# Search rounds begun ahead of their jobs, and attention masks made by GpSimd, in a two-layer decoder kernel

**Profiler page.** One profiled execution on the slowest core, in us unless ns is written; L12 is line 12 of the kernel. 1 busy time (PEld: TensorE's weight loads), 2 busy tenths in 40 slices (PEclk: granted clock), 3 DMA queues, 4 the chain that ended last, 5 costly groups with the idle time before them and its releaser, 6 DMA issues.

```text
span 1301.4 us, 19384 instructions
## 1 busy us (share of the span) xinstructions
PE 1272.3 (98%) x6746; PEld 1090.5 (84%) x6746; DVE 809.1 (62%) x1598; ACT 595.3 (46%) x1173; POOL 501.2 (39%) x679
## 2 busy tenths in 40 slices
PE   9999999999999999999999999999699999999997
PEld 8888889999998888888888888887589998888885
DVE  7444545555556546546888899668787777344233
ACT  8422145455455224213445766674566664124222
POOL 1641045554546533334500533320356657432200
PEclk9999999999999999999999999999799999999999
DMA  6232432111102432232321333322222202431122
GB/s 210 76 113 82 133 103 81 50 58 50 57 33 80 131 98 79 87 86 82 113 56 59 98 106 101 118 65 81 89 82 83 74 30 85 131 113 37 53 65 89
DMA packets 94638, 111.16 MB, mean 85 GB/s; under 512 B 10192, under 2 KB 56528, under 8 KB 94544
## 3 DMA queue, kind: packets, MB, share of 16 engines
q1 hardware_dynamic: 94544, 109.92, 27.5%
HBM read 78.96 MB, written 27.79 MB: 82 GB/s over the span
## 4 chain that ended last, share of the span: by engine, by line
PE 88%; DVE 6%; ACT 4%; issue 1%; POOL 0%; POOLq 0%; DVEq 0%; ACTq 0%
PE psum L2041 25%; PE psum L2042 25%; PE psum L2043 25%; PE psum L2279 5%; PE psum L2263 3%; ACT psum L1536 3%; PE psum L2247 2%; DVE act_lo L1649 2%; PE psum L2105 1%; DVE p L1789 1%; DVE cs L1976 1%; PE psum L2189 1%; PE psum L2087 1%; ACT act_hi L1439 1%; PE psum L2062 0%
## 5 line engine op out<-in xcount | busy, mean ns | idle before, releaser
L2041 PE MATMUL psum<-act_hi,ring_lo 128*128 128x512 f32 x640 | 251.8, 393 | 1.4 <-DVE act_lo L1649 0.7
L2042 PE MATMUL psum<-act_lo,ring_hi 128*128 128x512 f32 x640 | 249.3, 390 | 0.0
L2043 PE MATMUL psum<-act_hi,ring_hi 128*128 128x512 f32 x640 | 249.3, 390 | 0.0
L1390 POOL CAST ring_hi<-raw 128x512 fp32r<-128x512 f32 x120 | 80.8, 673 | 377.6 <-DMA raw<-in_dsa_w_in 172.7
L2041 PE MATMUL psum<-ring_hi,act_lo 128*128 128x512 f32 x432 | 169.7, 393 | 0.0
L2042 PE MATMUL psum<-ring_lo,act_hi 128*128 128x512 f32 x432 | 168.7, 390 | 0.0
L2043 PE MATMUL psum<-ring_hi,act_hi 128*128 128x512 f32 x432 | 168.6, 390 | 0.0
L1393 POOL TENSOR_TENSOR ring_lo<-raw,ring_hi 128x512 fp32r<-128x512 f32 x120 | 161.5, 1346 | 9.7
L1649 DVE TENSOR_TENSOR act_lo<-psum,act_hi 128x512 fp32r<-128x512 f32 (+2 forms) x228 | 125.0, 574 | 59.7 <-ACT act_hi L1439 33.1
L2041 PEld LDWEIGHTS psum<-act_hi,ring_lo 128*128 128x128 f32 x640 | 120.3, 188 | 27.4 <-DVE act_lo L1649 1.6
L2043 PEld LDWEIGHTS psum<-act_hi,ring_hi 128*128 128x128 f32 x640 | 120.3, 188 | 25.3
(11 more groups left out here) (313 smaller groups left out, 2546.5 us busy)
## 6 DMA issues: line engine op xcount, KB each, us to landing
raw<-in_dsa_w_in SPq DMA_DIRECT2D x48, 256.0 KB, 3.1
gz<-z_scratch SPq DMA_DIRECT2D x16, 512.0 KB, 3.5
raw<-in_ple_w_gate SPq DMA_DIRECT2D x32, 256.0 KB, 3.1
raw<-in_mla_w_in SPq DMA_DIRECT2D x19, 256.0 KB, 3.0
xr<-in_x_t SPq DMA_DIRECT2D x16, 256.0 KB, 6.6
z_scratch<-gz SPq DMA_DIRECT2D x16, 256.0 KB, 2.0
raw<-in_mla_w_out SPq DMA_DIRECT2D x16, 256.0 KB, 3.6
p<-in_x_t SPq DMA_DIRECT2D x16, 256.0 KB, 3.0
```

Source lines behind the costliest of these rows:

```text
L1390: last = nc.gpsimd.tensor_copy(dst, src[:, c0:c0 + cols])
L2041: nc.tensor.matmul(dst, lhs(1), rhs(0), start=start, stop=False)
L2042: nc.tensor.matmul(dst, lhs(0), rhs(1), start=False, stop=False)
L2043: return nc.tensor.matmul(dst, lhs(0), rhs(0), start=False, stop=stop)
```

**Timings so far.**

| what | before |
|---|---|
| median time, three runs | 1304.19 us |
| profiled execution: its time / its span | 1303.2 us / 1301.4 us |
| busy share PE, VectorE, ScalarE, GpSimd | 98%, 62%, 46%, 39% |
| matmuls on PE from 735 to 780 us (busy throughout) | 200 |
| PE busy / granted clock, 910 to 920 us | 2.93 us / 0.69 |
| PE busy / granted clock, 920 to 930 us | 6.03 us / 0.63 |
| VectorE busy, 910 to 920 / 920 to 930 / 930 to 960 us | 7.07 / 8.85 / 23.54 us |
| GpSimd busy, 910 to 920 / 920 to 930 / 930 to 960 us | 1.87 / 4.44 / 15.55 us |
| the two early masks on VectorE (line 1985) | 1.63 us together, from 923.74 us |

**Reference program.**

```python
def dsa_attention(q, k, v, q_idx, k_idx, w_idx, top_k):      # top_k = 256, S = 1024
    def block(i):                                            # 128 queries
        causal = key_pos[None, :] <= qpos[:, None]
        logits = jnp.einsum('bqhd,bkd->bqhk', qi, k_idx) * (IDX_DIM ** -0.5)
        score = jnp.einsum('bqhk,bqh->bqk', jax.nn.relu(logits), wi * (IDX_HEADS ** -0.5))
        score = jnp.where(causal[None], score, -jnp.inf)
        _, idx = lax.top_k(score, top_k)
        valid = idx <= qpos[None, :, None]
        s = jnp.einsum('bqgrd,bqkgd->bqgrk', qb, k_sel) * scale
        s = jnp.where(valid[:, :, None, None, :], s, -jnp.inf)
        pr = jax.nn.softmax(s, axis=-1)
        ...
def dsa_branch(h, pos, w_in, w_out):
    q, k, v, qi, ki, wi, z = jnp.split(h @ w_in, DSA_SPLITS, axis=-1)
    ...
    return (o * jax.nn.silu(z)) @ w_out
```

**Patch.** Two things are moved.

- In the kv and z loops a search round is opened ahead of its job and closed behind it, as it was already done in the q loop. The counts then stand ahead of the job's own VectorE and ScalarE work in the order of those engines, and the setting of the bit behind it. The second rounds at z jobs 1, 3 and 5 stay behind their jobs.
- All masks of layer 1's attention go from VectorE to GpSimd, with a semaphore `mk` on which VectorE waits at each score block. The two early masks come right behind the selections of their tiles; the other masks are queued in the order 0, 1, 4, 5, 2, 3, 6, 7, three of them ahead of the first block.

One `elif` at the z jobs becomes an `if`, so that job 15 also waits for its store slot.

```diff
+MASKS = [0, 1, 4, 5, 2, 3, 6, 7]
...
     def z_chunk(lay, i, base, prefetch=True, extra=None):
         for job in range(8):
+            st = search_begin() if lay else None
             if prefetch:
                 ahead(next_chunk(lay, i), job)
...
                 gate_free[slot] = now["z_st%d" % slot]
+                search_end(st)
             if extra:
                 extra(8 * (base // CW) + job)
...
         ahead(next_chunk(1, 2), t)
+        st = search_begin()
         kv_job(t)
-        search()
+        search_end(st)
...
     def z_extra(k):
-        search()
         if k in TWO_ROUNDS:
             search()
...
             kind, incs, kw = after_bits.pop(0)
             add(kind, incs, **kw)
+            if kw.get("t") in order[:2]:
+                mask_made[kw["t"]] = add("mask_first", {"mk": 1}, t=kw["t"]).after["mk"]
         if k == 14:
             for qb in order[:2]:
-                add("mask_first", None, t=qb)
-            for qb in order[:2]:
                 ps = att["n"] % 3
-                early.append((0, qb, e_step(s_step(1, 0, qb, max(first_q["ready"], k_ready[0]), first=True)), ps))
+                early.append((0, qb, e_step(s_step(1, 0, qb, max(first_q["ready"], k_ready[0]), first=True, mask=mask_made[qb])), ps))
...
             if h == 0 and i >= 2:
-                for t in (qb, order[i - 6]) if i >= 6 else (qb,):
-                    add("mask", None, t=t, a_full=act_free, first=i == 2)
+                for t in MASKS[0:3] if i == 2 else [MASKS[i]]:
+                    mask_made[t] = add("mask", {"mk": 1}, t=t, a_full=act_free, first=t == MASKS[0]).after["mk"]
...
+                elif k == "mask_first":
+                    t = n["t"]
+                    pool.wait_ge(sem["found"], s.before["found"])
+                    nc.gpsimd.tensor_scalar(mask_first(t), score_at(t), -1.0, -NEG, ALU.add, ALU.mult).then_inc(sem["mk"], 1)
+                elif k == "mask":
...
+                        last = nc.gpsimd.tensor_scalar(mask_at(t), score_at(t), -1.0, -NEG, ALU.add, ALU.mult)
+                    last.then_inc(sem["mk"], 1)
...
-                        elif s.before["z_st%d" % slot]:
+                        if s.before["z_st%d" % slot]:
                             dve.wait_ge(sem["z_st%d" % slot], s.before["z_st%d" % slot])
...
-                elif k == "mask_first":
-                    t = n["t"]
-                    dve.wait_ge(sem["found"], s.before["found"])
-                    linked(nc.vector.tensor_scalar(mask_first(t), score_at(t), -1.0, -NEG, ALU.add, ALU.mult))
...
                     else:
...
+                        dve.wait_ge(sem["mk"], n["mask"])
                         mask = mask_first(n["qb"]) if n["first"] else mask_at(n["qb"]).bitcast(F32)
```

More of the change, by code:

```diff
@@ L100 @@
               "xadd", "sg", "pp", "relu", "sc", "nb", "ex", "pn", "og", "stage", "trig",
-              "consts", "ones", "strip", "xsq", "xacc", "tok_ms", "tok_rs", "dg_hi", "dg_lo", "rb", "zr", "gr", "xt", "xsum", "vcopy", "found", "thr", "sgn", "widx", "w_hi", "w0", "fk", "tally", "cand", "pool_chain", "dve_chain", "fin", "k_low"]
+              "consts", "ones", "strip", "xsq", "xacc", "tok_ms", "tok_rs", "dg_hi", "dg_lo", "rb", "zr", "gr", "xt", "xsum", "mk", "vcopy", "found", "thr", "sgn", "widx", "w_hi", "w0", "fk", "tally", "cand", "pool_chain", "dve_chain", "fin", "k_low"]
 class Step:
@@ L408, in plan, with s_step @@
     order = [6, 7, 0, 1, 4, 5, 2, 3]
-    def s_step(lay, h, qb, q_ready, first=False, z_done=None):
+    mask_made = {}
+    def s_step(lay, h, qb, q_ready, first=False, z_done=None, mask=None):
         n = att["n"]
@@ L413, in s_step @@
         s = add("S", {"a_full": 1, "nb": 1}, ring="A", jobs=1, freed=["nb"], wide=True,
-                lay=lay, h=h, qb=qb, ps=n % 3, first=first, z_done=z_done, q_ready=q_ready, pe_ld=pe_at[h] if lay == 0 else 0)
+                lay=lay, h=h, qb=qb, ps=n % 3, first=first, z_done=z_done, mask=mask, q_ready=q_ready, pe_ld=pe_at[h] if lay == 0 else 0)
         return dict(lay=lay, ps=n % 3, qb=qb, bank=s.banks[0], nb=s.after["nb"])
@@ L904, in plan @@
                 ps = att["n"] % 3
-                args = s_step(1, h, qb, max(q_at[h], k_ready[h // GROUP]), z_done=p0_stored if h == 0 and i == 2 else None)
+                args = s_step(1, h, qb, max(q_at[h], k_ready[h // GROUP]), z_done=p0_stored if h == 0 and i == 2 else None,
+                              mask=mask_made[qb])
                 if i == 3 and pv:
@@ L1404, in _ @@
                     nc.gpsimd.tensor_copy(t2[:, S - P:S], tri[:]).then_inc(sem["strip"], 1)
+                elif k == "mask_first":
[3 more added lines that the diff above has]
+                elif k == "mask":
+                    t = n["t"]
+                    pool.wait_ge(sem["found"], s.before["found"])
+                    if n["first"]:
+                        pool.wait_ge(sem["a_full"], n["a_full"])
+                    if t < FULL:
+                        if t:
+                            nc.gpsimd.memset(mask_at(t)[:, 0:t * P].bitcast(F32), 0.0)
+                        last = nc.gpsimd.tensor_copy(mask_at(t)[:, t * P:(t + 1) * P], tri[:])
+                    else:
+                        last = nc.gpsimd.tensor_scalar(mask_at(t), score_at(t), -1.0, -NEG, ALU.add, ALU.mult)
+                    last.then_inc(sem["mk"], 1)
                 elif k == "E":
```

**Effect.** Run time went down by 0.77%.

The changed kernel takes 1294.07 us (median of four runs, 1292.77 to 1294.88) against 1304.14 us: ratio 0.9923, 95% interval [0.9905, 0.994]. That is 10.1 us faster; the forecast was 12.5.

What follows compares the result with a forecast made beforehand. TensorE bounds the kernel (98% busy) but idles behind VectorE and ScalarE: of about 14.5 us of loss some 2 stay and about 12.5 go, masks about zero, giving 1291.7 us, 1288 to 1297 in 8 of 10 cases.

Steps and rivals of the forecast that it cites:

- Where the lag comes from: Z jobs: multiplication and Silu stand ahead of the search round, so seven of ten rounds cost 5.6 us each.
- The price of a round: Z loop: a search round opened ahead of its job should cost about 4.2 us.
- Nine rounds from 837 us end near 875 us: Z jobs 1 to 8: the rounds' lag vanishes, so job 8's multiplication comes near 875 us, as TensorE does, not 887.13.
- Jobs 8 to 14 keep their 36 us: Late z jobs: selections and splits still take 36 us, so job 14's multiplication ends near 912 us.
- Some 2 us of the loss stay: TensorE wants job 14's bank near 910.5 us, its multiplication ends near 912; about 12.5 of 14.5 us go.
- The masks "about zero": Layer 1's attention: early masks (1.63 us) stand behind the releasing multiplication; later ones ease VectorE but load GpSimd: about zero.
- The way to slower: First head's blocks come late behind GpSimd's masks, rounds gain nothing as ScalarE limits: 1308 us; chance of slower 0.03.

**Why the prediction was right, and where it missed.**

The main cause: beside the z jobs, a search round opened ahead of its job no longer waits on ScalarE for that job's Silu. With this turn alone the kernel took 1291.72 us against 1303.5, 11.8 us less; with it alone taken out of the changed kernel, 1302.06. The whole change measured 1294.07 against 1304.14; its kv half gives some of the gain back, since with the kv loop alone put back the kernel took 1289.26.

- **Where the lag comes from: right.** The forecast said that multiplication and Silu stand ahead of a round's counts and make it cost 5.6 us. By the starts of ScalarE's counts such a round took 5.2 to 5.6 us, and one behind another 4.3 to 5.1, where the forecast had 4.0. In the trace the Silu waited 12.7 us for the multiplication from 832 to 880 us before, and 0.6 after. The span from the first of the z rounds' counts to the last fell from 51.08 to 43.99 us. The Trainium skill, on its page "PSUM — Partial Sum Buffer", section "Engine vs sequencer instructions", calls the queues of ScalarE, VectorE and GpSimd strict FIFO; the traces agree in both loops: with the 12.7 us, and with 5.0 us that the kv rotations waited for copies behind the counts.
- **The price of a round: nearly right.** Forecast 4.2 us, measured 4.4 over all ten (43.99 us) and 4.3 over the last nine (38.56).
- **The step that failed: "Nine rounds from 837 us end near 875 us".** They ended at 879. They took 38.56 us, near the forecast's 38, but began only at 840.47 us. The forecast priced the z loop and left out the kv loop, which the change turns too. There the copy of v fell behind the counts on ScalarE, and VectorE's rotation, which needs it, behind both: 5.61 us a round instead of 4.18. The q jobs regained little, and the last q round began at 826.17 us instead of 822.24. With the kv loop alone put back the kernel took 1289.26 us, and job 8's multiplication started at 875.68 us, where the forecast had it. That it fell so near is partly luck: its nine rounds began at 839.52 us and took 36.16.
- **What the traces leave to the kv loop.** Counted from the last step that both kernels share, the kv loop's lag was 1.66 us at the third z round. The nine rounds from there took 2.4 us more in the changed kernel's trace because the instructions that set the bits lasted longer (3.17 us beyond their usual 0.17 each, against 0.78). With both loops turned and the masks on VectorE the nine rounds took only 36.28 us, so the kv loop isn't shown to cause that part. That the kv turn costs time is shown by whole times, 1.55 us with the masks on VectorE (1293.27 against 1291.72) and 4.8 with them on GpSimd (1294.07 against 1289.26, 3.7 when each is set against its own runs of the kernel before); how much is not settled.
- **The forecast time, 1291.7 us,** is what the z turn alone took (1291.72). The forecast set kv and masks at nothing; the range held because what the kv turn costs is partly made good by the masks.
- **Jobs 8 to 14 keep their 36 us: right.** 36.01 us after the change, as before.
- **"Some 2 us of the loss stay": too low.** TensorE waited 5.6 us for job 14, and the clock fell again: 0.73 from 910 to 920 us. Twelve matmuls took 5.46 us there (915.87 to 921.33); at 200 in 45 us, as in an undisturbed stretch, they would have taken 2.7. In the trace with the kv loop put back job 8's multiplication came 3.35 us earlier, the wait was 1.5 us, the clock stayed at 1.00, and the span fell from 1293.0 to 1287.0 us: a lag can cost more than its own length. The 3.6 us of wait and the 2.8 us of clock beyond the forecast, less 1.3 us that the masks brought, make 5.1; the profiled execution fell short by 4.2 (8.3 us gained instead of 12.5). It is the slowest of the four; their median gained 10.1.
- **The masks "about zero": too low.** In the first head's blocks they bring 1.3 us: from job 15's multiplication on VectorE to the third group of eight transposes out of t on TensorE it takes 24.26 to 24.28 us in the three traces with masks on GpSimd, 25.53 to 25.56 in the three without. There VectorE lies on the path; with the masks on VectorE TensorE also waits 1.1 us for rows scaled by GpSimd, and with them on GpSimd it doesn't. By whole times the masks are not settled. With both loops turned the kernel took 1293.27 us with them back on VectorE, ratio 0.9922 [0.991, 0.9935], the same as with them on GpSimd; but in its profiled execution the ten rounds were 1.4 us shorter and job 14 cost TensorE 3.4 us, and the masks come too late to have changed the rounds. With the z loop alone turned, the kernel took 1291.72 us with the masks on VectorE and 1289.26 with them on GpSimd.
- **The way to slower** (GpSimd late with its row scalings, ScalarE the limit of the rounds) did not come. GpSimd was busy 21.7 of 30 us from 930 to 960 instead of 15.55, and no new wait for it appears in TensorE's list.

**What to carry to other kernels.**

When a two-engine exchange is laid over a stream of jobs, write down for every kind of job what each engine's in-order list has ahead of its half. The same turn helped where the job's own work on ScalarE waited for VectorE (z), and hurt where VectorE's work waited for ScalarE (kv). A lag on helper engines that costs nothing where it arises may be regained or may be paid at the next place where the bottleneck wants a buffer: with the z loop as before the kv lag was gone at z job 1, and with it turned it was not. So follow every loop that the diff touches up to that place. And before two traces are compared by the start of one instruction, count from the last step that both share, and look whether the instructions in between lasted as long.

**What the runs showed of the hardware.**

- TensorE's granted clock stayed at 1.00 from 910 to 920 us behind waits of 1.5 and 2.8 us; behind 3.4 us it was 0.83 there, and behind 5.6 us 0.73, with matmuls 0.43 us apart instead of 0.23 for a while. 0.43 is close to the lower level of 1.2 GHz against 2.4.
- VectorE's smallest instructions, 128x6 and usually 0.17 us, now and then last up to 1.30 us, on the path of the rounds. Rows of the changed kernel's VectorE timeline:

```profile
844.25 1.25 DVE L1959 SCALAR_TENSOR_TENSOR bits_u<-bits_u 128x6 uint32<-128x6 uint32 x1
...
849.24 0.17 DVE L1959 SCALAR_TENSOR_TENSOR bits_u<-bits_u 128x6 uint32<-128x6 uint32 x1
...
857.55 1.30 DVE L1959 SCALAR_TENSOR_TENSOR bits_u<-bits_u 128x6 uint32<-128x6 uint32 x1
```

  In the nine rounds up to job 8's multiplication those that set the bits add 3.17 us over 0.17 each in the changed kernel, 0.78 with the kv loop put back, 0.90 with both loops turned and the masks on VectorE, and 2.16 with the z loop alone turned. Without that excess the nine rounds take 35.4 us in all four. What causes it stays open.
- The later mask of 1024 keys took 0.69 us on VectorE and 1.05 on GpSimd, 1.5 times as long; the early mask of as many keys took 0.98 to 1.06 us on VectorE and 1.05 to 1.06 on GpSimd. The Trainium skill, on its page "Trainium Architecture — The Big Picture", section "The five engines, in one table", calls GpSimd's streaming elementwise work 2x slower than VectorE's; for this operation the measured 1.0 to 1.5 decides.
